# A two-block transformer kernel on one core: the up products of three MLPs in one piece, not in two column halves

**Profiler page.** One profiled execution on the slowest core, in us unless ns is written; L12 is line 12 of the kernel. 1 busy time (PEld: TensorE's weight loads), 2 busy tenths in 40 slices (PEclk: granted clock), 3 DMA queues, 4 the chain that ended last, 5 costly groups with the idle time before them and its releaser, 6 DMA issues.

```text
span 2054.7 us, 29593 instructions
## 1 busy us (share of the span) xinstructions
PE 1982.3 (96%) x11317; PEld 1697.1 (83%) x11317; DVE 1658.3 (81%) x2464; ACT 1112.3 (54%) x1529; POOL 144.8 (7%) x258
## 2 busy tenths in 40 slices
PE   7999989999999999999999999999999999998998
PEld 6877889989878778888777888888888888787886
DVE  5888678888979977989987788887788889876665
ACT  5555454455664365567436654554655664365553
POOL 3000000000014000001300000000000013000000
PEclk9999999999999999999999999999999999999999
DMA  8536466677666656555656667777766566554653
GB/s 266 194 125 202 165 196 199 197 237 236 203 154 188 203 179 195 195 162 177 213 168 190 215 218 245 234 236 240 242 217 206 157 196 212 192 177 133 209 181 122
DMA packets 196716, 404.64 MB, mean 197 GB/s; under 512 B 15815, under 2 KB 18067, under 8 KB 196576
## 3 DMA queue, kind: packets, MB, share of 16 engines
q1 hardware_dynamic: 187888, 387.50, 58.8%
q0 software_dynamic: 8688, 15.25, 2.5%
HBM read 396.74 MB, written 1.10 MB: 194 GB/s over the span
## 4 chain that ended last, share of the span: by engine, by line
PE 72%; issue 10%; DVE 10%; ACT 5%; DMA 3%; POOL 0%; DVEq 0%; POOLq 0%; ACTq 0%
PE gps L1212 13%; PE gps L1213 13%; PE gps L1214 13%; PE gps L1236 6%; PE gps L1219 5%; PE gps L1221 5%; PE gps L1220 5%; PE gps L1238 3%; DVE wlo L2138 3%; PE aps L1148 2%; ACT whi L1609 2%; PE gps L1196 2%; PE aps L994 1%; PE aps L1120 1%; DMA raw<-w_conv_o 1%
## 5 line engine op out<-in xcount | busy, mean ns | idle before, releaser
L2138 DVE TENSOR_TENSOR wlo<-raw,whi 128x1024 fp32r<-128x1024 f32 (+1 forms) x648 | 760.8, 1186 | 249.2 <-ACT whi L1609 246.4
L1609 ACT ACTIVATE whi<-raw 128x1024 fp32r<-128x1024 f32 (+1 forms) x648 | 660.4, 1027 | 546.5 <-PE gps L1214 390.4
L1212 PE MATMUL gps<-whi,both 128*128 128x512 f32 x1624 | 650.9, 401 | 9.8 <-DVE wlo L2138 9.6
L1213 PE MATMUL gps<-wlo,both 128*128 128x512 f32 x1624 | 636.0, 392 | 0.0
L1214 PE MATMUL gps<-whi,both 128*128 128x512 f32 x1624 | 635.7, 391 | 0.0
L1212 PEld LDWEIGHTS gps<-whi,both 128*128 128x128 f32 x1624 | 307.0, 189 | 82.7 <-DVE wlo L2138 14.2
L1214 PEld LDWEIGHTS gps<-whi,both 128*128 128x128 f32 x1624 | 306.7, 189 | 65.7
L1213 PEld LDWEIGHTS gps<-wlo,both 128*128 128x128 f32 x1624 | 307.2, 189 | 61.0
L1219 PE MATMUL gps<-both,whi 128*128 128x256 f32 x960 | 276.0, 287 | 1.5 <-DVE wlo L2138 1.5
L1221 PE MATMUL gps<-both,wlo 128*128 128x256 f32 x960 | 271.6, 283 | 0.0
L1220 PE MATMUL gps<-both,whi 128*128 128x256 f32 x960 | 271.5, 283 | 0.0
(11 more groups left out here) (311 smaller groups left out, 1754.9 us busy)
## 6 DMA issues: line engine op xcount, KB each, us to landing
raw<-w_in SPq DMA_DIRECT2D x232, 512.0 KB, 4.4
raw<-w_ff SPq DMA_DIRECT2D x192, 512.0 KB, 4.6
raw<-ada_wT SPq DMA_DIRECT2D x96, 512.0 KB, 4.4
raw<-w_attn_o SPq DMA_DIRECT2D x24, 512.0 KB, 3.9
raw<-w_gmlp_o SPq DMA_DIRECT2D x24, 512.0 KB, 3.7
raw<-w_conv_o SPq DMA_DIRECT2D x24, 512.0 KB, 4.3
raw<-w_out SPq DMA_DIRECT2D x24, 512.0 KB, 4.7
raw<-w_gate SPq DMA_DIRECT2D x20, 512.0 KB, 4.5
```

Source lines behind the costliest of these rows:

```text
L1212: mm(om, ah, whi[:, q, i, :], start=first, stop=False)
L1213: mm(om, ah, wlo[:, q, i, :], start=False, stop=False)
L1609: A_(part(whi, jb, q), raw_part(jb, q), ACT.Copy).then_inc(hi_done[q], 1)
L2138: tt(part(wlo, jb, q), raw_part(jb, q), f32(part(whi, jb, q)), ALU.subtract).then_inc(lo_done[q], 1)
```

**Old kernel.**

| | us |
|---|---|
| median of 3 runs (2055.91, 2057.78, 2058.86) | 2057.78 |
| profiled execution | 2056.55 |
| its span, from the first to the last instruction | 2054.7 |
| TensorE busy in it | 1982.3 |
| VectorE busy | 1658.3 |
| ScalarE busy | 1112.3 |

**Reference program.**

```python
def sq_relu_mlp(h, w1, w2):
    return jnp.square(jax.nn.relu(h @ w1)) @ w2

def second_block(...):
    for l in range(DEPTH_2):                 # 2 layers
        last = l == DEPTH_2 - 1
        ...
        h2 = modulate(rms_norm(x, ffn_pre_g[l]), sh2, sc2)
        x = x + g2 * rms_norm(sq_relu_mlp(h2, w_ff1[l], w_ff2[l]), ffn_post_g[l])
        if not last:
            ...
            xc = xc + gc2 * rms_norm(sq_relu_mlp(hc2, w_ff1[l], w_ff2[l]), ffn_post_g[l])
    return x
```

**Modification.** The 21 halved products become whole ones:

```diff
@@ -438,7 +438,7 @@
         for jb in f1:
-            jb.halved = jb.c in ((1, 2, 3, 4, 5, 6, 7))
+            jb.halved = False
         return f1, f2
```

**After the run.** New time over old: 1.0024, so close to no change.

The changed kernel takes 2062.61 us (median of 12 runs), the kernel before 2057.23 us (12 runs): a ratio of 1.0024, with a 95% interval of 1.0016 to 1.0032. The forecast was 2061.7 us, with a range of 2059.0 to 2064.4. The change is slower in both. Both intervals hold the forecast step of 3.9 us, 1.0019, and both hold 1.002, so they do not tell on which side of 0.2% the change lies.

A forecast was written before the change was run, and what follows sets the result against it. The prediction took the distance between TensorE's matmul starts as the bound in the MLPs. 4.5 us for third matmuls less 0.55 for a vanished wait gave +3.9 us on the median 2057.78: 2061.7 us, range 2059.0 to 2064.4.

The forecast's parts named there:

- forecast step of 3.9 us: Whole kernel: 4.5 us for the third matmuls less 0.55 us for a vanished wait, +0.19% on the median.
- What bounds the kernel: In the MLPs the distance between TensorE's matmul starts sets the time; evacuations count only where TensorE waits for them.
- Matmul time of a product, +0.213 us: In 21 up products, three matmuls replace each pair: 11.52 us in place of 11.307, +4.5 us in all.
- 13.3 ns more: Explanation of the matmul term: each matmul takes 13.3 ns beyond its columns at 2.4 GHz, at 256 and 512 columns.
- which reads two strips: Explanation of the matmul term: a pair's wide matmul reads two strips and so takes 233 ns against 226.7.
- Weights at half the pace, -0.55 us: Product near 1188 us: made whole, it wants its weight units later, so TensorE's wait for a low half goes, -0.55 us.
- Release of weights and evacuation at nothing: Up products: weight units freed at another pace and evacuation only at the product's end both cost 0.
- the cover of the third quarter: Context MLP down products: the third quarter's first weight load comes 5.24 us after the start, leaving 0.14 us in hand.
- The first rival: Third quarter of context down products waits at four places, 0.15 to 0.6 us each: +0.6 to +2.4 us, chance 0.13.
- The relief of VectorE: Rival: 35 us less VectorE work removes the 2.4 us wait at the transposes ahead of 1516.7 us; chance 0.05.
- The 2.5 ns a matmul of the Trainium skill: Skill's N/2.4 + 2.5 ns per warm matmul would make the third matmuls cost 1.7 us in place of 4.5.
- The clock: Rival: one more or less 1.2 GHz stretch after a TensorE wait, 1.7 us, gives 2060.0 or 2063.4 us; chance 0.13.

The follow-up runs named there:

- the first comparison: The changed kernel against the kernel before, 12 runs each: ratio 1.0024; a second comparison on other runs gave 1.0014 (1.0002 to 1.0025).
- three_in_half: Kernel before, products still halved, the wide matmul of each pair made as two of 256 columns: median 2060.41 us, ratio 1.0012 to the kernel before.
- one_whole: Kernel before with only the context MLP's product near 1188 us whole, the 20 others halved: 2058.06 us in one execution.
- late_sums: Changed kernel with the conditioning sums of the context MLP's up products 5 and 7 moved from first to last quarter: 2061.05 us in one execution.

**Why the prediction was right.**

The forecast of 2061.7 us is 0.9 below the measured 2062.61. Part of that closeness is luck: the medians of the first comparison lie 5.4 us apart, of which the MLP stretches of the traces explain 3.75.

- **What bounds the kernel**: right. In the MLPs nothing but the distance between matmul starts and TensorE's own waits moved the time; 27 us less on VectorE brought nothing.
- **Matmul time of a product, +0.213 us**: right to a hundredth, in 21 products of 21, and `three_in_half` makes it alone, without the rest of the change. The explanation put behind the number was half wrong. "13.3 ns more" for a matmul was measured at 256, 384 and 512 columns and does not hold at 128, where the load is the floor, 111 ns; at 256 columns that floor is just hidden. And "which reads two strips" is refuted: laid side by side they cost as much. The sum did not rest on either, as it went by the lengths of products of both forms.
- **Weights at half the pace, -0.55 us**: right; 11.86 to 11.51 us, in the change and in `one_whole`, which is +0.21 for the third matmul and -0.55 for the wait.
- **Release of weights and evacuation at nothing**: right, with the cover of the third quarter 0.2 us thick in place of the 0.1 that was reckoned. The step from VectorE's end to the matmul takes 0.15 us, not the 0.05 that the prediction read. The first rival was real, and `late_sums` shows what it costs: 0.70 us a place when the low part comes 0.8 us later. Of these 0.60 are the late start of the third quarter, so the lost cover of the load costs 0.1 us and not the 0.2 of the prediction.
- **The relief of VectorE**: did not reach the chain behind; the wait at 1517 us is 2.4 us as before.
- **The 2.5 ns a matmul of the Trainium skill**: not in these products, which have 13.3 ns at 256, 384 and 512 columns. The prediction left out what the same section of the Trainium skill (TensorE: Matmul & The Clock Gate, section "Back-to-back issue gap") says beside the formula: it is for an isolated matmul, and a stream with weight loads has some 81 ns a matmul at 128 columns and 131 ns at 512. These do not fit either; the runs have 111.5 and 226.7.
- **The clock**: right that such stretches come and go; the one behind 1517 us costs 1.4 us (13.36 against 11.96), where the prediction took 1.7. It misread what stands ahead of one of its two stretches: before 1095 us TensorE waits 2.3 us for the low half of a weight unit, not for a norm. That the clock makes all of the scatter is not shown: the same code ahead of the MLPs differs by up to 7.9 us, and five traces that all have 27.3 us at 1.2 GHz in it still differ by 3.3 us (1140.85 to 1144.18).

The sum gave 3.9 us; the trace shows 2.47 and 1.28 in the MLP stretches, 3.75; the timings gave 1.0024 and 1.0014, one on either side of 1.0019.

**What to carry to other kernels.**

Where one engine's stream is gapless, take the time of a piece from the distance between starts in both forms, if the trace holds both: that gave the answer to a hundredth of a microsecond, while every explanation of the difference had flaws. When a matmul is split, count loads, not only columns: here a split down to 256 columns cost 7 ns a pair, and one down to 128 columns cost 103 ns more, because the pieces no longer streamed longer than a load takes. And before a step is put at the end of a product, compute when its reader's first weight load is wanted, and what stands ahead of it on its engine.

**What the runs showed of the hardware.**

- In a row of matmuls of one width, each behind its own load of 128 x 128 fp32r weights (fp32 in the form that the kernel's `whi`, `wlo` and `both` have), one starts 111 to 112 ns behind the last at 128 columns, 120 at 256, 173.3 at 384 and 226.7 at 512: the columns at 2.4 GHz and 13.3 ns, with a floor near 111 ns.
- The floor is one of loads. With widths 256, 128, 128 and 256 a pair takes 463 ns, 116 for each, and the loads start 0.11 to 0.12 us apart, while the two narrow matmuls take 0.18 us together from start to start. By columns and 13.3 ns alone the pair would take 373.
- 512 and 256 columns by turns take 353 ns where the sum is 346.7; four and four, 351; and in one run some products took 346.6 by turns, from 1345 us on for two products, while those after 1389 us took 353 again. What sets it is open.
- The matmuls of the attention and the transposes in the same trace, whose operands are plain fp32, keep another distance: 215 ns at 256 columns (1589.53 to 1589.96 us for two) and 109 at 128 (sixteen take 1.91 us where one is listed as 0.27), so twice the time of the columns at 2.4 GHz and about 2 ns. What sets it was not tested. Before:

```profile
1589.53 0.59 PE L1096 MATMUL aps<-kvb,QP 128*128 128x256 f32 x2
1589.96 0.59 PE L1095 MATMUL aps<-kvb,QP 128*128 128x256 f32 x2
...
1178.24 1.91 PE L994 MATMUL aps<-ident,Yc 128*128 128x128 f32 x16
```
